# Gelu times gate on ScalarE, one expert at a time, and diagonals and sums one step nearer to the dots in four of six tiles

**Profiler page.** One profiled execution on the slowest core, in us unless ns is written; L12 is line 12 of the kernel. 1 busy time (PEld: TensorE's weight loads), 2 busy tenths in 40 slices (PEclk: granted clock), 3 DMA queues, 4 the chain that ended last, 5 costly groups with the idle time before them and its releaser, 6 DMA issues.

```text
span 3124.2 us, 29862 instructions
## 1 busy us (share of the span) xinstructions
PE 2528.3 (81%) x8924; PEld 1444.4 (46%) x8924; DVE 2114.7 (68%) x5266; ACT 733.4 (23%) x1871; POOL 1448.5 (46%) x1284
## 2 busy tenths in 40 slices
PE   7899785898796779989997769788889677777666
PEld 2586542666483232356663224466647323232223
DVE  4532578887669994346549753778766899866665
ACT  1021022552112221134212210155311222211111
POOL 0000065654456776436547754565445344444452
PEclk9889897999998999989999989889999899988988
DMA  8856397887897999999999987988888799999996
GB/s 334 307 187 230 123 362 303 315 326 285 336 349 285 382 382 412 415 377 415 416 406 389 369 306 286 339 326 306 291 327 317 287 425 419 424 394 426 425 426 283
DMA packets 259358, 1071.00 MB, mean 343 GB/s; under 512 B 29440, under 2 KB 32256, under 8 KB 225664
## 3 DMA queue, kind: packets, MB, share of 16 engines
q0 software_dynamic: 184320, 805.39, 66.1%
q1 hardware_dynamic: 71712, 253.16, 21.6%
q10 hardware_dynamic: 3168, 10.55, 0.9%
HBM read 1065.67 MB, written 3.31 MB: 342 GB/s over the span
## 4 chain that ended last, share of the span: by engine, by line
PE 41%; DVE 24%; DMA 19%; issue 10%; POOL 4%; ACT 2%; DVEq 0%; SPq 0%; ACTq 0%; POOLq 0%
PE psum L782 10%; PE psum L872 6%; DMA ring<-in_peer_uv,experts 6%; PE psum L861 6%; DMA work<-in_peer_uv,experts 6%; PE psum L1031 5%; DVE ring L1297 4%; POOL ring L1752 3%; DMA ring<-in_peer_u,experts 3%; PE psum L1013 3%; PE psum L823 2%; PE psum L897 2%; DVE work L1394 2%; DMA work<-in_peer_u,experts 2%; DVE work L1297 2%
## 5 line engine op out<-in xcount | busy, mean ns | idle before, releaser
L782 PE MATMUL psum<-ring,wdiag 128*128 128x512 f32 x1376 | 712.7, 663 | 217.5 <-ACT wdiag L1074 169.6
L1752 POOL DMA_INDIRECT ring<-in_peer_u,experts x372 | 454.4, 1222 | 919.4 <-DVE dots L1297 439.1
L782 PEld LDWEIGHTS psum<-ring,wdiag 128*128 128x128 f32 x1376 | 279.0, 212 | 615.2 <-issue 535.3
L782 PE MATMUL psum<-work,wdiag 128*128 128x512 f32 x808 | 425.6, 671 | 160.9 <-ACT wdiag L1074 147.5
L1752 POOL DMA_INDIRECT ring<-in_peer_v,experts x410 | 438.1, 1068 | 216.8 <-issue 113.5
L1297 DVE CUSTOM_DVE_ANT_0 work<-work 128x1024 f32<-128x1024 f32 x270 | 327.2, 1224 | 160.0 <-DMA work<-in_peer_u,experts 85.2
L1297 DVE CUSTOM_DVE_ANT_0 ring<-ring,work 128x1024 f32<-128x1024 f32 x242 | 293.3, 1225 | 152.4 <-DMA ring<-in_peer_uv,experts 83.5
L1297 DVE CUSTOM_DVE_ANT_0 ring<-ring,h2a 128x1024 f32<-128x1024 f32 x256 | 304.8, 1220 | 66.8 <-DMA ring<-in_peer_u,experts 66.3
L782 PEld LDWEIGHTS psum<-work,wdiag 128*128 128x128 f32 x808 | 162.1, 212 | 406.3 <-issue 378.3
L1065 ACT ACTIVATE acts<-dots 128x2 f32<-128x2 f32 x384 | 77.8, 203 | 1015.7 <-DVE dots L1297 928.6
L872 PE MATMUL psum<-work,wring 128*128 128x256 f32 (+1 forms) x1696 | 308.7, 341 | 0.0
(11 more groups left out here) (203 smaller groups left out, 2961.9 us busy)
## 6 DMA issues: line engine op xcount, KB each, us to landing
wring<-in_wpack SPq DMA_DIRECT2D x374, 512.0 KB, 7.2
ring<-in_wpack SPq DMA_DIRECT2D x94, 512.0 KB, 5.5
ring<-in_peer_v,experts POOLq DMA_INDIRECT x410, 7.2
ring<-in_peer_u,experts POOLq DMA_INDIRECT x372, 6.9
work<-in_rows ACTq DMA_DIRECT2D x4, 1024.0 KB, 8.5
work<-in_peer_u,experts POOLq DMA_INDIRECT x140, 6.6
work<-in_peer_uv,experts POOLq DMA_INDIRECT x130, 12.7
work<-in_rpb ACTq DMA_DIRECT2D x2, 1024.0 KB, 12.3
```

The lines of the kernel that those rows point to most:

```text
L782: last = nc.tensor.matmul(psum[:, 6 + q, :], wdiag[:, SUM_NO[e] % SMALL, :], row("v", e)[:, 512 * q:512 * (q + 1)], start=(e % KSEL == 0), ...
L1752: pool.indirect_dma_start(dst, None, table, index).then_inc(got[ROW_SLOT[key]], 16)
```

**Starting point.**

- median of 3 runs: 3122.66 us
- the profiled execution: 3125.99 us, span 3124.2 us, granted TensorE clock 0.916
- TensorE matmul: 2528.3 us (81%)
- VectorE: 2114.7 us (68%)
- GpSimd: 1448.5 us (46%)
- ScalarE: 733.4 us (23%), 1871 instructions
- chain that ended last: PE 41%, DVE 24%, DMA 19%, issue 10%, POOL 4%, ACT 2%
- DMA: 1071.00 MB, mean 343 GB/s

**Reference program.**

```python
experts = (i1 * PEER_N_KEYS + i2)                       # 128 per token
gates = jax.nn.softmax(best_s, axis=-1)                 # 128 per token
act = gelu(einsum('td,tkd->tk', xt, take(u_tab, e)), approximate=False) * g
ffn = einsum('tk,tkd->td', act, take(v_tab, e))
```

**Modification.** The multiplication by the gates goes from VectorE (one instruction for a pair) to ScalarE (one Identity with a scale for each expert), in the same step as the gelu, behind the step's diagonals; a new semaphore `gates_ready` tells ScalarE that the gates are there. VectorE no longer waits there for the gelu and for old diagonals; its dots wait for the gelu of four steps earlier. In the first four tiles the weights are made one step after the dots, the diagonals two and the sums three.

```diff
--- before.py
+++ after.py
@@ -94,7 +94,7 @@
 
 
 
-GELU_AT, WTS_AT, DIAG_AT, SUM_AT = done_at(1, 1), done_at(2, 1), done_at(3, 2), done_at(4, 2)
+WTS_AT, DIAG_AT, SUM_AT = done_at(1, 1), done_at(2, 2), done_at(3, 2)
 PLACES = SUM_AT[-1] + 1
 
 
@@ -106,7 +106,7 @@
     return out
 
 
-GELU_IN, WTS_IN, DIAG_IN, SUM_IN = steps_at(GELU_AT), steps_at(WTS_AT), steps_at(DIAG_AT), steps_at(SUM_AT)
+WTS_IN, DIAG_IN, SUM_IN = steps_at(WTS_AT), steps_at(DIAG_AT), steps_at(SUM_AT)
 V_LAG = 6
 U_SMALL, V_SMALL, U_MORE, V_MORE = 4, 7, 5, 5
 RINGS = U_SMALL + V_SMALL
@@ -699,7 +699,7 @@
         lam_in, lam_out, sq_in, sq_out, psq_in, psq_out = (sem(n) for n in ("lam_in", "lam_out", "sq_in", "sq_out", "psq_in", "psq_out"))
         negmax_ready, weights_ready = sem("negmax_ready"), sem("weights_ready")
         outs_ready, merge_done, x_ready = sem("outs_ready"), sem("merge_done"), sem("x_ready")
-        best_ready, gate_exp, experts_ready = sem("best_ready"), sem("gate_exp"), sem("experts_ready")
+        best_ready, gate_exp, gates_ready, experts_ready = (sem(n) for n in ("best_ready", "gate_exp", "gates_ready", "experts_ready"))
         got = [sem(f"got{i}") for i in range(CELLS + PACKED)]
         dots_ready, gelu_ready, wts_ready, diags_made, rows_added, rows_acc = (
             sem(n) for n in ("dots_ready", "gelu_ready", "wts_ready", "diags_made", "rows_added", "rows_acc"))
@@ -1058,7 +1058,7 @@
                                          bias=consts[:, K_EPS:K_EPS + 1], scale=scale).then_inc(sq_out, 1)
 
                 def expert_step(g):
-                    for p in GELU_IN[g]:
+                    for p in WTS_IN[g]:
                         es = STEP_EXPERTS[p]
                         act.wait_ge(dots_ready, es[-1] + 1)
                         s = es[0] % SMALL
@@ -1073,6 +1073,16 @@
                                 act.wait_ge(rows_added, d - SMALL + 1)
                             nc.scalar.activation(wdiag[:, d % SMALL, :], ident, ACT.Identity, scale=wts[:, e % SMALL:e % SMALL + 1])\
                                 .then_inc(diags_made, 1)
+                    for p in WTS_IN[g]:
+                        es = STEP_EXPERTS[p]
+                        act.wait_ge(gelu_ready, p + 1)
+                        act.wait_ge(gates_ready, es[0] // (HG * TOPK) + 1)
+                        if es[0] >= SMALL and sums_before(es[-1] + 1 - SMALL, True):
+                            act.wait_ge(rows_acc, sums_before(es[-1] + 1 - SMALL, True))
+                        for e in es:
+                            s, tk = e % SMALL, EXPERT_TILES[e // KSEL][1] * KSEL + e % KSEL
+                            last = nc.scalar.activation(wts[:, s:s + 1], acts[:, s:s + 1], ACT.Identity, scale=gates[:, tk:tk + 1])
+                        last.then_inc(wts_ready, 1)
 
                 def expert_work(it):
                     kind, n = it[0:2]
@@ -1291,21 +1301,13 @@
                             m = [n_ for n_, (l_, ts) in enumerate(STAGES) if l_ == l and t in ts][0]
                             evacuated(dve, ("h2", m, STAGES[m][1].index(t), 0))
                             evacuated(dve, ("h2", m, STAGES[m][1].index(t), 1))
+                        if STEP_EXPERTS[g][-1] >= SMALL:
+                            dve.wait_ge(gelu_ready, STEP_OF[STEP_EXPERTS[g][-1] - SMALL] + 1)
                         for e in STEP_EXPERTS[g]:
                             u, key = row("u", e), rows_of_dot(e)
                             dve.wait_ge(got[ROW_SLOT[key]], 16 * ROW_USE[key])
                             nc.vector.tensor_tensor_reduce(u, u, h2_of(t), 1.0, 0.0, ALU.mult, ALU.add,
                                                            dots[:, e % SMALL:e % SMALL + 1]).then_inc(dots_ready, 1)
-                    for p in WTS_IN[g]:
-                        e, size = STEP_EXPERTS[p][0], len(STEP_EXPERTS[p])
-                        s, tk = e % SMALL, EXPERT_TILES[e // KSEL][1] * KSEL + e % KSEL
-                        dve.wait_ge(gelu_ready, p + 1)
-                        if e >= SMALL:
-                            dve.wait_ge(diags_made, sums_before(e - SMALL + size, False))
-                        if e >= SMALL and sums_before(e - SMALL + size, True):
-                            dve.wait_ge(rows_acc, sums_before(e - SMALL + size, True))
-                        nc.vector.tensor_tensor(wts[:, s:s + size], acts[:, s:s + size], gates[:, tk:tk + size], ALU.mult).then_inc(wts_ready, 1)
-
                 def add_row(e):
                     n, w, v_row = e // KSEL, wts[:, e % SMALL:e % SMALL + 1], row("v", e)
                     dve.wait_ge(wts_ready, STEP_OF[e] + 1)
@@ -1542,7 +1544,7 @@
                     dve.wait_ge(gate_exp, HEAD_GROUPS * TILE_NO[(l, t)] + g + 1)
                     link(nc.vector.tensor_reduce(stat[:, 0:HG], gt, AX.X, ALU.add))
                     link(nc.vector.reciprocal(stat[:, 32:32 + HG], stat[:, 0:HG]))
-                    link(nc.vector.tensor_tensor(gt, gt, spread(stat[:, 32:32 + HG].unsqueeze(2), 2, TOPK), ALU.mult))
+                    nc.vector.tensor_tensor(gt, gt, spread(stat[:, 32:32 + HG].unsqueeze(2), 2, TOPK), ALU.mult).then_inc(gates_ready, 1)
                     yield
 
                 for l in range(DEPTH):
```

**Outcome.** The kernel now needs 1.0% more time.

The changed kernel took 3159.36 us, the median of 6 runs (3151.07 to 3166.15); the kernel before took 3125.64 us beside it. The ratio is 1.0104, with a 95% interval of 1.0085 to 1.0123: 1% slower. (The ratios here are not exactly the quotients of the two medians beside them.) The prediction had 3104 us, faster, and its range ended at 3133 us.

The account below looks back on a forecast made before the run. TensorE and VectorE were taken to share the path beside mixers, VectorE and DMA with experts alone, DMA in the last two tiles. 16 + 5 + 6 - 8 = 19 us saved, so 3104 us; range 3070 to 3133 us.

Parts of the forecast that it names:

- The step that failed: GpSimd's queue: earlier sums free `v` rows one step sooner, much of its waiting is slack; 5 us saved.
- 6 us for two ends of tiles: Two ends of tiles, where the next stage waits for the finished tile: a step fewer saves perhaps 3 us each.
- The strongest way to the other side: Mixers: added ScalarE work and shorter distance make TensorE wait for diagonals and evacuations; 3142 us; slower by over 1%: 0.08.
- first term: VectorE's path, first four tiles: 60 us of multiplications removed, about 40 us can count, 16 us saved.
- 8 us charged for ScalarE: Mixer stretches: evacuations come later because ScalarE, at 56 of 100 us there, gets 768 multiplications; 8 us lost.
- about 40% of the path in the first four tiles: VectorE's share of the path in those tiles, applied to about 40 us removed: 16 us saved.
- In the last two tiles DMA sets the pace: Last two tiles: DMA full at 425 GB/s, VectorE at 63%; a third of the 60 us removed does not count.

**Why the prediction was wrong.**

The main cause of the loss: the sum of an expert's `v` row was moved one step (two experts) nearer to the dots, and the request for that row was not. GpSimd's queue asks for a `v` row six experts behind the `u` rows. Asking four behind, with all else as in the changed kernel, took 3113.23 us against 3125.64 us for the kernel before and 3159.36 us for the changed one. Asking eight behind in the kernel before, with its sums left in place, gave the same loss: 3162.9 us, ratio 1.0105.

**How the numbers fit.** In tile 0 (the first 128 experts) of the kernel before, the request for a `v` row went out 11.1 us after the expert's own dot (the median over experts 16 to 119 of the tile), since the small ring of `u` rows (four buffers) makes the queue wait for dots. A row in the ring took 7.2 us to land (median over all tiles). That makes 18.3 us from the dot to the row, and a step took 8.8 us there. With sums four steps behind, three whole steps (26.4 us) lie between; with sums three steps behind, two (17.6 us). As an estimate from these numbers, a slack of 8 us became a lack of 1 us in an average step, and more in the uneven ones. Sums start later than at the earliest possible moment, so the slack that the traces show is larger, but it shrank as much. Of experts 16 to 119 of tile 0, VectorE makes the sums of 74 or 75; this is how long their rows had been there when the sum began (median), and how many sums began within 0.5 us of the landing:

```
                                      slack, us    sums at the landing
kernel before                            11.7           1 of 74
changed kernel                            3.5          17 of 75
changed, requests four behind            11.8           1 of 75
before, requests eight behind             3.9          17 of 74
```

The two kernels with the loss are alike here, and so are the two without it. In tile 1, with nine `u` buffers, the request went out 3.6 us after the dot and a step took 6.8 us: 10.8 us needed, 13.6 us there, still enough in an average step. So tile 0 lost 29 us and tile 1 lost 1 us. Tile 3 has the small ring too, and its slack fell as in tile 0 (from 12.3 to 3.1 us, VectorE's sums), yet it lost 8 us in the changed kernel's trace, about 17 us with the steps moved and no multiplication on ScalarE, and 21 us with requests eight behind. Why it lost less than tile 0 is open.

**Why a late row costs more than its own wait.** All engines follow one order. TensorE and VectorE stop at the sum, VectorE's next dots come later, and GpSimd can't ask for the next `u` row before a dot frees its buffer; the next `v` request stands behind that one in the same queue. GpSimd's wait for dots grew from 433.9 to 521.0 us, and from 532 to 536 us of the changed kernel, for one, no DMA ran at all. This chain is read from the program's order and the timeline; its parts were not measured one by one.

**The step that failed: what the earlier sums do to the rows.** The prediction took them for a gain of 5 us, because `v` buffers are free sooner. That part happened: GpSimd's wait for TensorE's sums fell from 98.5 to 27.7 us. What was left out, that is put at nothing, is the other end of the same buffer: a sum that comes sooner needs its row sooner. With the shift alone (weights, diagonals and sums a step nearer, nothing multiplied on ScalarE) the kernel took 3167.53 us, ratio 1.0122, that is 38 us lost; this includes VectorE's longer wait for the gelu (190.0 us, 50.1 before), which the whole change does not have. The prediction's sum also had 6 us for two ends of tiles that come a step sooner; no run isolates it. The two terms together were 11 us for the shift. The whole change with requests four behind measured 0.9961, and the change with diagonals and sums in their old place 0.9980: about 6 us between them, and the intervals overlap, so even that gain is not settled.

**The strongest way to the other side was named wrongly.** The prediction saw the danger in ScalarE, with TensorE waiting for diagonals and evacuations, and gave 3142 us for it. TensorE's wait for diagonals fell from 317.1 to 267.0 us, and was 311.4 us where the rows came in time; ScalarE's share of the change, measured alone, was a small gain. The price that the prediction named, 0.1 us "more than is saved" in each of 384 steps, is 38 us above the kernel before, which gives 3161 us; 3142 us is 38 us above the forecast of 3104 us. That 3161 us lies next to the measured 3159.36 us is luck, since another wait made the loss.

**ScalarE's part: right in sign and near in size, from a first term that was too large.** The prediction had 16 us saved on VectorE's path and 8 us charged for ScalarE, 8 us net. With ScalarE's multiplications (one step after the dots) and diagonals and sums in their old place the kernel took 3120.08 us against 3125.64 us, ratio 0.9980 (0.9964 to 0.9995), about 6 us. The two terms were not measured one by one, but the first began from too much: it took 384 instructions of 155 ns for 60 us of VectorE, and VectorE's busy time fell by 34.1 us in the changed kernel. It also gave VectorE about 40% of the path in the first four tiles; in the chain of the kernel before, VectorE has 29% of the time from 393 to 2450 us. As an estimate, two thirds of 34.1 us at 29% are 7 us, and 6 us were measured, so nothing is seen of the 8 us charged for ScalarE. The timeline of the kernel before shows why busy time fell so little:

```profile
1504.57 0.15 DVE L1307 TENSOR_TENSOR wts<-acts,gates 128x2 f32<-128x2 f32 x1
1504.64 1.28 DVE L1319 SCALAR_TENSOR_TENSOR acc<-work,wts,acc 128x1024 f32<-128x1024 f32 x1
```

The next instruction starts 0.07 us after a start of one that "takes" 0.15 us: the records of small instructions overlap. It is the same on ScalarE, where 768 records of 279 ns (214 us) added 148.5 us, or 193 ns each. The Trainium skill, "Perfetto Trace Analysis", section "Optimizing Scalar/DVE Operations", says so of these two engines: the reported latency is about twice the busy time of the data access, because the half that acknowledges the write overlaps with the next instruction. The trace agrees for VectorE: 0.07 us from start to start beside a record of 0.15 us. It does not for these instructions of ScalarE, whose 193 ns are more than half of 279 ns.

**What held.** In the last two tiles DMA sets the pace (425 GB/s before and after) and the change does nothing there: the distance between the two kernels went from 43.8 us at the first dot of tile 4 to 39.7 us at the last dot.

**What to carry to other kernels.**

A buffer that is filled by a request and emptied by a use has two margins: from the use to the next request, and from the request to the use. Moving the use widens one and narrows the other, so before a consumer is moved nearer, work out the time from its request to its use (distance in steps times the length of a step) and compare it with the time to landing, in the stage where the request goes out latest after its dot; if the time is short, move the request by as much. And what an engine gains when a small instruction goes can be less than the record says (here 34.1 us where the records add up to 60 us): read the distance between starts.

**What the runs showed of the hardware.**

Two instructions of ScalarE for 128x1 values took 279 ns each in the records, longer than one gelu of 128x2 values (203 ns). At the place shown in tile 0, TensorE did nothing from 532 to 540 us and its granted clock was 0.50, the lower of its two levels, from 536 to 544 us. The four matmuls that came next took 3.78 us, where six of the same form had taken 3.28 us just before the pause:

```profile
526.96 3.28 PE L782 MATMUL psum<-ring,wdiag 128*128 128x512 f32 x6
...
542.66 3.78 PE L782 MATMUL psum<-ring,wdiag 128*128 128x512 f32 x4 [12.43 <-DMA ring<-in_peer_v,experts]
```

So a late row can also make the work behind it slower. Over whole executions nothing is seen of it: the granted clock was 0.913 to 0.922 in six executions of the changed kernel and 0.912 to 0.919 in 17 of the kernel before. Why the kernel with requests four behind also beats the kernel before (0.9961, in part more than ScalarE's 0.9980, whose interval it overlaps slightly) is open: in its one trace tile 3 took 595.9 us against 618.4 us, while tile 0 took 567.7 us against 561.2 us, and no run isolates that.
